# Five norms of a hybrid decoder step on Trainium2: the root of the mean square by token in three columns, spread by products with the identity

## The chip, the cores and the metric

The kernel runs on one core of one Trainium2 chip. A core has TensorE (PE, with its weight loads shown apart as PEld), VectorE (DVE), ScalarE (ACT), GpSimd (POOL) and SyncE (SP), which issues the loads. The metric is the device time of one execution in microseconds.

## The reference

One inference step of a two-layer decoder in fp32: 256 tokens of a prompt and eight sequences of eight tokens, T = 320 tokens in all, D = 1024 features. Each of the two layers is a mixer (gated DeltaNet with HGRN2 heads, then Mamba-2 SSD) and a mixture of 16 experts. Ahead of each of these four, and at the very end, the input is normalised:

```
def _rmsnorm(x, gain):
    xf = xf * lax.rsqrt(jnp.mean(xf * xf, axis=-1, keepdims=True) + EPS)
    return (xf * gain.astype(jnp.float32)).astype(x.dtype)
...
h = _rmsnorm(x, p['norm_mix'][layer]) * (1 + sc_m) + sh_m        # before the mixer
h = _rmsnorm(x, p['norm_ffn'][layer]) * (1 + sc_f) + sh_f        # before the experts
```

with the shifts and scales from a product of the conditioning vector with w_ada. The fifth norm is norm_final.

## The kernel before, in words

The residual x lies in SBUF by feature: 128 partitions, and 8 blocks (DK) of T = 320 columns, one column a token. So the mean square of a token is a sum over partitions and blocks. The five norms run in order: norm 1 ahead of layer 0's mixer, norm 2 ahead of its experts, norm 3 ahead of layer 1's mixer, norm 4 ahead of its experts, norm 5 at the end.

One norm before the change goes through three engines and back:

- ScalarE squares the eight blocks of x into SQUARES (`squares_of_x`, L1394), each as soon as VectorE has added the residual to it (in norms 2 and 4 block by block, in norms 3 and 5 four blocks at a time, in norm 1 when x has landed).
- TensorE sums them (`norm_sum`, L734): eight products with the 128x128 matrix of ones as weights and 320 moving columns, summed in one bank. Every partition of the bank then has the sums of all 320 tokens. An fp32 product is two weight loads and two matmuls in the trace, so a norm has 16 records of each.
- ScalarE takes the root of the whole bank into rs, 128x320 (`root`, L1417).
- VectorE takes the reciprocal of rs (`root_in`, L1800), and `normalise` multiplies x by it: first the 64 tokens of the sequences in all eight blocks at once (L1806), with scale and shift (L1807, L1808), then the prompt's 256 tokens block by block (L1816). Scale and shift of the prompt are shared between ScalarE (`scaled`, L1402, even blocks) and VectorE (L1813, odd blocks). The last norm has `final_norm` (L1829) instead, with rs as an operand too.

The order of the work on each engine is that of the program; engines wait for each other by semaphores. TensorE writes eight banks, four that ScalarE reads (`bank_for_act`) and four that VectorE reads (`bank_for_dve`), each four in turn. In norm 1 the conditioning stands between the sum and `normalise`: four groups of products of w_ada (L702), which ScalarE copies (L1411), TensorE turns (L716, products with 9 moving columns) and VectorE takes in (L1790). In the other norms nothing stands there. After `normalise` TensorE's next work reads h: L847 (norm 1), L1182 (norms 2 and 4, the router), L1061 (norm 3). The router (`route`) goes on with short steps, among them L1199, three products by tile of tokens.

The products of w_in and w_out are L685 (320 moving columns), those of the experts L1216 (gathering, 128 columns) and L1246 (512 columns), and their combining L1279 (320 columns).

Of the kernel before, what the change touches and what calls it, by code (L numbers as in the profile page):

```python
# [19 lines left out]
ALU = mybir.AluOpType  # L20
ACT = mybir.ActivationFunctionType
# [4 lines left out]
P = 128  # L26
D = 1024
DK = D // P
PROMPT = 256
SEQS, SEQ_LEN = 8, 8  # L30
T = PROMPT + SEQS * SEQ_LEN
C = 64
# [45 lines left out]
TILES = 3  # L78
# [95 lines left out]
def spread(ap, axis, n):  # L174

    ap = ap.unsqueeze(axis)
    shape = list(ap.shape)
    shape[axis] = n
    return ap.to_broadcast(shape)


def trunk_program(nc, a, out):
    with ExitStack() as ctx:
        def sb(name, cols, parts=P):
            return ctx.enter_context(nc.sbuf_tensor(name, [parts, cols], F32))

        def sem(name):
            return ctx.enter_context(nc.semaphore(name))
# [4 lines left out]
        x = sb("x", DK * T)  # L193
        h = sb("h", DK * T)
# [5 lines left out]
        convst = sb("convst", SXBC * SEQS * PAD)  # L200
        convnew = sb("convnew", SXBC * MODS * PAD)
        rs = sb("rs", T)
        overflow = ctx.enter_context(nc.sbuf_tensor("overflow", [1, 2], mybir.dt.int32))
        by_rank = ctx.enter_context(nc.sbuf_tensor("by_rank", [1, E], mybir.dt.int32))
        pool_cols = (nc.sbuf_usable_end - nc.sbuf_base) // 4 - 64
# [5 lines left out]
        def K(name, parts=P):  # L211
            at, n = CONST[name]
            return const[0:parts, at:at + n]

        def W(name):
            at, n = SMALL[name]
            return small[:, at:at + n]

        ones, ident = K("ones"), K("ident")
# [5 lines left out]
        eps = K("eps")  # L225
        fold = K("fold")
        one_col = ones[:, 0:1]
# [156 lines left out]
        SQUARES = HTOK[:, 0:DK * T]  # L384
# [50 lines left out]
        act_full, act_free = sem("act_full"), sem("act_free")  # L435
        dve_full, dve_free = sem("dve_full"), sem("dve_free")
# [3 lines left out]
        to_act = sem("to_act")  # L440
        to_dve = sem("to_dve")
# [28 lines left out]
        x_ready = sem("x_ready")  # L470
        squares_ready = sem("squares_ready")
        normed = sem("normed")
        h_scaled = sem("h_scaled")
        h_shifted = sem("h_shifted")
        stored = sem("stored")
# [165 lines left out]
        def _(pe):  # L641
            n = Count()

            def bank_for_act():
                i = n.n.get(id(act_full), 0)
                if i >= BANKS:
                    pe.wait_ge(act_free, n.at(act_full, 1 - BANKS))
                n.up(act_full)
                return psum[i % BANKS]
# [22 lines left out]
            def from_dve():  # L672
                pe.wait_ge(pe_from_dve, n.up(pe_from_dve))
# [22 lines left out]
            def cond_product():  # L696

                b = bank_for_act()
                for k0 in (0, 4):
                    w = next_slot().rearrange("p (k n) -> p k n", n=BANK)  # L700
                    for kk in range(4):
                        mm = pe.matmul(b[kk * STRIP:(kk + 1) * STRIP, :], cs[:, (k0 + kk) * STRIP:(k0 + kk + 1) * STRIP], w[:, kk, :],  # L702
                                       start=(k0 == 0), stop=(k0 == 4))
                    if k0 == 0:
                        mm.then_inc(weights_used, 1)
                mm.then_inc(act_full, 1)
                slot_read(act_full)
# [12 lines left out]
            def conditioning(groups):  # L720

                for i in range(len(groups)):
                    cond_product()
                    if i:
                        cond_turn()
                if groups:
                    cond_turn()

            def norm_sum():

                b = bank_for_act()
                for kk in range(DK):
                    pe.wait_ge(squares_ready, n.up(squares_ready))
                    mm = pe.matmul(b[:, 0:T], ones, SQUARES[:, kk * T:(kk + 1) * T], start=(kk == 0), stop=(kk == DK - 1))  # L734
                mm.then_inc(act_full, 1)

            def h_ready(kk):

# [603 lines left out]
            from_act()  # L1342
            for layer in range(2):
                conditioning(COND_FIRST[layer])
                if layer == 0:
                    pe.wait_ge(tails_in, 32)
                from_dve()
                if layer == 0:
                    ab()
                else:  # L1350
                    ssd()
                from_dve()
                projections(h if layer == 0 else CO1, DK if layer == 0 else SX, 2, bank_for_dve, dve_full)
                norm_sum()
                from_dve()
                experts(layer)
                norm_sum()


        @block.scalar  # L1360
        def _(act):
            n = Count()
# [15 lines left out]
            def tell(what):  # L1378

                act.sem_inc(what, 1)  # L1380
# [34 lines left out]
            def root(scale, dst=rs[:, :]):  # L1415
                b = bank()
                act.activation(dst, b[:, 0:T], ACT.Sqrt, scale=scale, bias=eps).then_inc(act_free, 1)  # L1417
                act.wait_ge(act_free, n.at(act_full))
                tell(to_dve)

# [249 lines left out]
            def experts(layer):  # L1670
# [48 lines left out]
                with act.If(act.value_load(overflow[0:1, layer:layer + 1], min_val=0, max_val=1) > 0):  # L1719
                    with act.Fori(0, E) as e:  # L1720
# [2 lines left out]
                            ins = act.activation(SIL[:, f * T:(f + 1) * T], psum[f][:, 0:T], ACT.Silu)  # L1723
                        ins.then_inc(left_silu[layer], 1)

            act.wait_ge(x_in, 16)
            squares_of_x(False)
            act.wait_ge(cond_in, 16)
            act.activation(cs[:, :], cs[:, :], ACT.Silu).then_inc(pe_from_act, 1)
            act.wait_ge(consts_in, 32)  # L1730
            for layer in range(2):
                root(1.0 / D)
                conditioning(COND_FIRST[layer])
                scaled(layer, 0)
                if layer == 0:
                    ab()
                else:
                    ssd()
                squares_of_x(True)
                root(1.0 / D)  # L1740
                scaled(layer, 24)
                experts(layer)
                squares_of_x(True)
            root(1.0 / D)


        @block.vector
        def _(dve):
            n = Count()

            def bank():
                i = n.n.get(id(dve_full), 0)
                n.up(dve_full)
                dve.wait_ge(dve_full, n.at(dve_full))
                return psum[BANKS + i % BANKS]
# [6 lines left out]
            def step(ins):  # L1762
                ins.then_inc(dve_step, 1)
                dve.wait_ge(dve_step, n.up(dve_step))

            def tell(what):

                dve.sem_inc(what, 1)  # L1768

            def done(ins, what):  # L1770
                step(ins)
                tell(what)
# [4 lines left out]
            tt, ts, stt, cp = dve.tensor_tensor, dve.tensor_scalar, dve.scalar_tensor_tensor, dve.tensor_copy  # L1777

            def v3(ap, k_):
                return ap.rearrange("p (k n) -> p k n", k=k_)  # L1780
# [16 lines left out]
            def root_in():  # L1797

                from_act()
                step(dve.reciprocal(rs[:, :], rs[:, :]))  # L1800

            def normalise(first):

                xs, hs = (v3(ap[:, :], DK)[:, :, PROMPT:T] for ap in (x, h))
                h4 = hs.rearrange("p k (b l) -> p k b l", l=SEQ_LEN)
                step(tt(hs, xs, spread(rs[:, PROMPT:T], 1, DK), ALU.mult))  # L1806
                step(tt(h4, h4, spread(modv[:, first + DK:first + 2 * DK, 1:MODS], 3, SEQ_LEN), ALU.mult))  # L1807
                tt(h4, h4, spread(modv[:, first:first + DK, 1:MODS], 3, SEQ_LEN), ALU.add).then_inc(pe_from_dve, 1)  # L1808

                def shifted(kk):  # L1810
                    hp = h[:, kk * T:kk * T + PROMPT]
                    dve.wait_ge(dve_step, n.up(dve_step))
                    ts(hp, hp, modv[:, first + DK + kk, 0:1], modv[:, first + kk, 0:1], ALU.mult, ALU.add).then_inc(h_shifted, 1)  # L1813

                for kk in range(DK):
                    ins = tt(h[:, kk * T:kk * T + PROMPT], x[:, kk * T:kk * T + PROMPT], rs[:, 0:PROMPT], ALU.mult)  # L1816
                    if kk % 2 == 0:
                        ins.then_inc(normed, 1)
                        if kk:
                            shifted(kk - 1)  # L1820
                    else:
                        ins.then_inc(dve_step, 1)
                shifted(DK - 1)

            def final_norm():

                for kk in range(DK):
                    cols = slice(kk * T, (kk + 1) * T)
                    ins = stt(h[:, cols], x[:, cols], W("norm_final")[:, kk:kk + 1], rs[:, :], ALU.mult, ALU.mult)  # L1829
                    if kk % 2:  # L1830
                        ins.then_inc(out_ready, 1)

# [547 lines left out]
            def overflow_pass(layer):  # L2380
# [29 lines left out]
                for kk in range(DK):  # L2410
                    step(residual(YACC[:, kk * T:(kk + 1) * T], kk, 40, step))

            dve.wait_ge(consts_in, 32)
            for layer in range(2):
                modv = mods[layer]
# [7 lines left out]
                for kk in range(DK):  # L2423
                    b = bank()
# [204 lines left out]
```

## Time and profile before

| | us |
|---|---|
| three timed runs, median | 1483.67 |
| lowest, highest | 1482.41, 1491.77 |
| the profiled execution, its own time | 1481.56 |
| its span in the trace | 1479.7 |
| TensorE busy | 1317.1 (89%) |
| VectorE busy | 560.7 (38%) |
| ScalarE busy | 267.5 (18%) |

All times of the trace are of the one profiled execution, in us from the span's start. The busy time of TensorE is an upper bound of what it does, since matmuls overlap. The chain of waits is followed back from the last instruction, at each step to what released it. The granted clock is the share of TensorE's full clock (2.4 GHz) that the chip allowed: 1.00 or 0.50.

### The profile page before, as it was taken

The page shows a single profiled execution, that of the slowest core. Times are in us where ns is not written, and L with a number is a line of the kernel's source. Part 1 is how long each engine was busy: PE and PEld are TensorE (multiplying, and loading weights), DVE is VectorE, ACT ScalarE, POOL GpSimd, SP SyncE. Part 2 cuts the span into 40 slices and gives each one's busy share as a digit, 9 for nine tenths or more (in the row PEclk, how much of TensorE's full clock was granted, in tenths as well). Part 3 has the DMA queues.
Part 4 walks back from the last instruction along what each step waited for, and adds up shares of the span by engine and source line. Part 5 has one row for each costly group of instructions (what it writes and reads, how often), then busy time and mean ns, then how long its engine had stood idle before and what let it go on. Part 6 is the DMA issues. An engine that isn't in the chain of part 4 may idle for free.

```text
span 1479.7 us, 19809 instructions
## 1 busy us (share of the span) xinstructions
PE 1317.1 (89%) x8104; PEld 772.3 (52%) x8104; DVE 560.7 (38%) x1296; ACT 267.5 (18%) x520; POOL 33.0 (2%) x31
## 2 busy tenths in 40 slices
PE   5988999989699999996999998778789789999995
PEld 2665777756354444443666665334456454444442
DVE  1544663452612232234544003667721522223224
ACT  2332223120211000002333112122000210100001
POOL 0000000000000000000000002110000000000000
PEclk8999999889999999998999999778799899999998
DMA  9403123487199999956233633132550099999961
GB/s 390 192 0 132 58 88 149 177 335 301 59 420 419 419 411 390 386 226 244 91 110 129 249 114 114 64 118 89 213 236 0 3 413 420 417 418 403 389 265 37
DMA packets 53135, 336.23 MB, mean 227 GB/s; under 512 B 5184, under 2 KB 5696, under 8 KB 15536
## 3 DMA queue, kind: packets, MB, share of 16 engines
q1 hardware_dynamic: 51664, 323.52, 54.8%
q0 software_dynamic: 1376, 11.36, 2.0%
q8 instruction: 69, 1.13, 0.3%
q14 instruction: 26, 0.21, 0.0%
HBM read 318.90 MB, written 15.96 MB: 226 GB/s over the span
## 4 chain that ended last, share of the span: by engine, by line
PE 80%; DVE 9%; issue 4%; DMA 3%; ACT 2%; POOL 1%; SPq 0%; DVEq 0%; ACTq 0%; PEldq 0%; POOLq 0%
PE bank L685 28%; PE bank L1246 22%; PE bank L1216 6%; PE bank L1279 5%; PE bank L702 3%; PE bank L763 2%; DVE pool L2225 1%; DMA pool<-moe_w_up_in 1%; DMA pool<-w_ada_in 1%; PE bank L716 1%; PE bank L734 1%; PE bank L1161 1%; DVE pool L2219 1%; PE bank L1090 1%; PE bank L827 1%
## 5 line engine op out<-in xcount | busy, mean ns | idle before, releaser
L685 PE MATMUL bank<-h,pool 128*128 128x320 f32 x1280 | 359.3, 440 | 10.4 <-ACT pool L1482 3.3
L1246 PE MATMUL bank<-pool 128*32 128x512 f32 (+1 forms) x2304 | 341.0, 594 | 13.8 <-PE bank L1246 6.4
L685 PEld LDWEIGHTS bank<-h,pool 128*128 128x128 f32 x1280 | 242.9, 192 | 116.7 <-issue 14.5
L1246 PEld LDWEIGHTS bank<-pool 128*32 128x32 f32 (+1 forms) x2304 | 106.8, 118 | 228.2 <-issue 214.9
L1279 PE MATMUL bank<-pool 128*128 128x320 f32 x256 | 79.4, 456 | 19.0 <-issue 12.2
L1216 PE MATMUL bank<-pool 128*128 128x128 f32 (+1 forms) x768 | 91.6, 276 | 0.0
L1216 PEld LDWEIGHTS bank<-pool 128*128 128x128 f32 (+1 forms) x768 | 88.1, 190 | 2.0
L1279 PEld LDWEIGHTS bank<-pool 128*128 128x128 f32 x256 | 48.0, 197 | 61.9 <-issue 47.2
L685 PE MATMUL bank<-pool 128*128 128x320 f32 x256 | 71.5, 443 | 5.4 <-DVEq L1768 5.0
L2345 DVE SCALAR_TENSOR_TENSOR x<-bank,mod,x 128x256 f32<-128x256 f32 x64 | 30.7, 480 | 115.6 <-PE bank L1279 115.6
L2345 DVE SCALAR_TENSOR_TENSOR x<-bank,pool,x 128x256 f32<-128x256 f32 x64 | 30.7, 479 | 112.0 <-PE bank L1279 112.0
L685 PEld LDWEIGHTS bank<-pool 128*128 128x128 f32 x256 | 49.7, 195 | 27.2 <-DVEq L1768 5.5
L1862 DVE SCALAR_TENSOR_TENSOR pool<-pool,small 128x344 f32<-128x344 f32 x108 | 62.3, 577 | 3.8
L1692 ACT ACTIVATE pool<-bank 128x512 f32<-128x512 f32 x32 | 19.1, 597 | 227.8 <-PE bank L1216 227.8
L702 PE MATMUL bank<-pool,cs 128*32 128x512 f32 x384 | 55.4, 698 | 4.3 <-DMA pool<-w_ada_in 1.7
L2360 DVE TENSOR_TENSOR pool<-bank,pool 128x512 f32<-128x512 f32 x16 | 11.1, 692 | 113.4 <-PE bank L1246 113.4
L1860 DVE TENSOR_SCALAR pool<-pool,small 128x344 f32<-128x344 f32 x36 | 14.4, 399 | 89.9 <-ACTq L1380 89.8
L1148 PE MATMUL bank<-pool 32*128 32x512 f32 x64 | 29.6, 872 | 20.9 <-DVE pool L2227 20.2
L1394 ACT ACTIVATE pool<-x 128x320 f32<-128x320 f32 x40 | 16.7, 462 | 142.6 <-DVE x L1841 115.5
L1715 ACT ACTIVATE pool<-bank 128x512 f32<-128x512 f32 x32 | 17.4, 594 | 131.8 <-PE bank L1246 131.8
L1790 DVE TENSOR_TENSOR pool<-bank,small 128x36 f32<-128x36 f32 x12 | 2.3, 196 | 89.9 <-PE bank L716 89.3
L716 PEld LDWEIGHTS bank<-const,cond 128*128 128x128 f32 x192 | 24.3, 200 | 21.9 <-ACTq L1380 11.3
(400 smaller groups left out, 1241.2 us busy)
## 6 DMA issues: line engine op xcount, KB each, us to landing
pool<-moe_w_gate_in SPq DMA_DIRECT2D x64, 1024.0 KB, 12.0
pool<-moe_w_up_in SPq DMA_DIRECT2D x64, 1024.0 KB, 14.6
pool<-moe_w_down_in SPq DMA_DIRECT2D x64, 1024.0 KB, 9.7
pool<-w_ada_in SPq DMA_DIRECT2D x48, 1024.0 KB, 8.9
pool<-ssd_w_in_in SPq DMA_DIRECT2D x20, 1024.0 KB, 6.8
pool<-ab_w_in_in SPq DMA_DIRECT2D x16, 1024.0 KB, 22.6
pool<-ssd_state_in SPq DMA_DIRECT2D x4, 2048.0 KB, 10.9
ssd_s_out<-pool SPq DMA_DIRECT2D x4, 2048.0 KB, 8.0
```

The costliest lines, as they stand in the source:

```text
L685: mm = pe.matmul(b[:, 0:T], ws[kk // 4][:, kk % 4, mt * P:(mt + 1) * P], rhs[:, kk * T:(kk + 1) * T], start=(kk == 0), stop=(kk == nk - 1))
L702: mm = pe.matmul(b[kk * STRIP:(kk + 1) * STRIP, :], cs[:, (k0 + kk) * STRIP:(k0 + kk + 1) * STRIP], w[:, kk, :], start=(k0 == 0), stop=(k0 ...
L716: mm = pe.matmul(b[:, mt * MODS:(mt + 1) * MODS], cond[:, at * BANK + mt * P:at * BANK + (mt + 1) * P], fold, start=True, stop=True)
L763: mm = pe.matmul(b[half(o), (i - first) * width:(i - first + 1) * width], lhs(i, o), rhs(i, o), start=True, stop=True)
L1148: pe.matmul(bank_for_dve()[:, :], BM[q][rows_, a_ * P:(a_ + 1) * P], XEND[q][rows_, 2 * BANK:3 * BANK], start=True, stop=True).then_inc(dv ...
L1216: mm = pe.matmul(b[:, q * P:(q + 1) * P], HTOK[0:k_, c * D + kk * P:c * D + (kk + 1) * P], OH[0:k_, c * P:(c + 1) * P], start=(c == 0 and ...
L1246: mm = pe.matmul(b[at:at + w_, :], lhs(kk0 + kk)[:, at:at + w_], ws[e][:, o_:o_ + BANK], start=(first and kk == 0), stop=(last and kk == p ...
L1279: pe.matmul(b[:, 0:T], YE[p_ % 2][:, kk * P:(kk + 1) * P], PT, start=True, stop=True).then_inc(dve_full, 1)
L1692: act.activation(XT[p_ % 2][:, i * BANK:(i + 1) * BANK], b[:, :], ACT.Copy).then_inc(act_free, 1)
L1715: act.activation(YE[p_ % 2][:, i * BANK:(i + 1) * BANK], b[:, :], ACT.Copy).then_inc(act_free, 1)
L1862: ins = stt(cv, up[:, j:j + CVW], w[:, f * TAPS + j:f * TAPS + j + 1], cv, ALU.mult, ALU.add)
L2345: stt(xk, b[:, 0:PROMPT], modv[:, 40 + kk, 0:1], xk, ALU.mult, ALU.add)
```

## The change

The sum of squares is turned round. A block's squares are now the weights, 128 (or, for the last tile of tokens, 64) columns of them at a time, and the moving operand is one column of ones: 24 products a norm, which give the sums by token, in three columns of a bank (128 tokens in each of the first two, 64 in the third). ScalarE takes the roots of these three columns in two instructions into a small buffer root_of, VectorE the reciprocal of 128x3. Then a new step on TensorE, `norm_rows`, waits for that and spreads the columns back: three products with a column of root_of, repeated 128 times, as weights and the identity as the moving operand put 1/root of every token into every partition of a bank, and `normalise` and `final_norm` read this bank where they read rs. In norm 1 `norm_rows` stands behind the conditioning. root_of is filled with ones at the start, and a semaphore roots_ready is added.

```diff
+        root_of = sb("root_of", TILES)
...
             def norm_sum():
                 b = bank_for_act()
                 for kk in range(DK):
                     pe.wait_ge(squares_ready, n.up(squares_ready))
-                    mm = pe.matmul(b[:, 0:T], ones, SQUARES[:, kk * T:(kk + 1) * T], start=(kk == 0), stop=(kk == DK - 1))
+                    for c in (0, 2, 1):
+                        at, k_ = kk * T + c * P, min(P, T - c * P)
+                        mm = pe.matmul(b[0:k_, c:c + 1], SQUARES[:, at:at + k_], one_col, start=(kk == 0 and c == 0), stop=(kk == DK - 1 and c == 1))
                 mm.then_inc(act_full, 1)
+
+            def norm_rows():
+
+                pe.wait_ge(roots_ready, n.up(roots_ready))
+                b = bank_for_dve()
+                for c in range(TILES):
+                    at, k_ = c * P, min(P, T - c * P)
+                    mm = pe.matmul(b[:, at:at + k_], root_of[0:k_, c:c + 1].to_broadcast([k_, P]), ident[0:k_, 0:k_], start=(c == 0), stop=(c == TILES - 1))
+                mm.then_inc(dve_full, 1)
...
             for layer in range(2):
                 conditioning(COND_FIRST[layer])
+                norm_rows()
                 if layer == 0:
                     pe.wait_ge(tails_in, 32)
                 from_dve()
...
                 norm_sum()
+                norm_rows()
                 from_dve()
                 experts(layer)
                 norm_sum()
+            norm_rows()
...
+            def roots_of_tokens():
+                b = bank()
+                act.activation(root_of[:, 0:2], b[:, 0:2], ACT.Sqrt, scale=1.0 / D, bias=eps)
+                act.activation(root_of[0:C, 2:3], b[0:C, 2:3], ACT.Sqrt, scale=1.0 / D, bias=eps[0:C, :]).then_inc(act_free, 1)
                 act.wait_ge(act_free, n.at(act_full))
                 tell(to_dve)
...
             def root_in():
 
                 from_act()
-                step(dve.reciprocal(rs[:, :], rs[:, :]))
+                done(dve.reciprocal(root_of[:, :], root_of[:, :]), roots_ready)
 
             def normalise(first):
 
+                rows = bank()
...
-                step(tt(hs, xs, spread(rs[:, PROMPT:T], 1, DK), ALU.mult))
+                step(tt(hs, xs, spread(rows[:, PROMPT:T], 1, DK), ALU.mult))
...
-                    ins = tt(h[:, kk * T:kk * T + PROMPT], x[:, kk * T:kk * T + PROMPT], rs[:, 0:PROMPT], ALU.mult)
+                    ins = tt(h[:, kk * T:kk * T + PROMPT], x[:, kk * T:kk * T + PROMPT], rows[:, 0:PROMPT], ALU.mult)
...
                 shifted(DK - 1)
+                dve.sem_inc(dve_free, 1)
 
             def final_norm():
 
+                rows = bank()
...
-                    ins = stt(h[:, cols], x[:, cols], W("norm_final")[:, kk:kk + 1], rs[:, :], ALU.mult, ALU.mult)
+                    ins = stt(h[:, cols], x[:, cols], W("norm_final")[:, kk:kk + 1], rows[:, 0:T], ALU.mult, ALU.mult)
```

The five calls of `root` on ScalarE become calls of `roots_of_tokens`; `root` itself stays for other norms of the mixer.

## Rows read from the trace of the kernel before

**Rows 1.** The page: shares of the chain that ended last, by engine.
```profile
PE 80%; DVE 9%; issue 4%; DMA 3%; ACT 2%; POOL 1%; SPq 0%; DVEq 0%; ACTq 0%; PEldq 0%; POOLq 0%
```

**Rows 2.** The chain of waits, norm 2: start us, us, what.
```profile
372.43 4.56 PE bank L734 x16
377.01 0.54 ACT rs L1417
...
377.69 2.17 DVE rs L1800
379.88 0.70 DVE h L1806
```

**Rows 3.** The timeline and the chain of waits, norm 3.
```profile
685.90 4.81 PE L734 MATMUL bank<-pool,const 128*128 128x320 f32 x16
...
688.29 2.43 PE bank L734 x8
...
693.54 0.70 DVE h L1806
```

**Rows 4.** The timeline, norm 1: start, us, engine, line, what.
```profile
9.29 6.97 PE L734 MATMUL bank<-pool,const 128*128 128x320 f32 x16 [9.29 <-DMA small<-small_in]
...
26.28 1.85 PE L716 MATMUL bank<-const,cond 128*128 128x9 f32 x8 [0.16 <-PE bank L702]
...
29.29 0.15 PEld L702 LDWEIGHTS bank<-pool,cs 128*32 128x32 f32 x4 [1.03 <-DMA pool<-w_ada_in]
...
31.72 1.92 PE L716 MATMUL bank<-const,cond 128*128 128x9 f32 x16 [0.19 <-PE bank L702]
...
34.30 0.69 DVE L1806 TENSOR_TENSOR h<-x,rs 128x512 f32<-128x512 f32 x1
```

**Rows 5.** The timeline, short instructions of the two routers.
```profile
388.77 0.20 ACT L1676 ACTIVATE pool<-bank 128x32 f32<-128x32 f32 x1
...
393.25 0.21 DVE L2280 TENSOR_TENSOR pool<-pool 128x48 f32<-128x48 f32 x1
393.57 0.94 PE L1199 MATMUL bank<-pool,const 128*128 128x16 f32 x6 [2.49 <-DVEq L1768]
...
1175.11 1.58 PE L1199 MATMUL bank<-pool,const 128*128 128x16 f32 x6 [2.49 <-DVEq L1768]
...
1175.62 0.17 DVE L2284 RECIPROCAL pool<-pool 128x3 f32<-128x3 f32 x1
```

**Rows 6.** Lines L1879 and L2373: ns min/median/max, first and last start.
```profile
L1879 DVE TENSOR_TENSOR h<-h,bank x8: 486/487/489, 313.6 to 333.2; 128x320 f32<-128x320 f32 x8
...
L2373 DVE TENSOR_TENSOR pool<-pool,rs x16: 491/491/493, 435.7 to 1446.8; 128x320 f32<-128x320 f32 x16
```

**Rows 7.** Stretches: length, each engine's busy us, granted clock, DMA share, GB/s.
```profile
377.00:379.20 2.20, 0.00 (x0) 0.00 (x0) 1.51 (x1) 0.53 (x1) 0.00 (x0) 1.00 0.00 0
379.50:383.10 3.60, 0.00 (x0) 0.00 (x0) 3.50 (x8) 0.64 (x2) 0.00 (x0) 0.50 0.00 0
...
261.10:266.70 5.60, 5.56 (x53) 5.16 (x53) 5.14 (x15) 0.37 (x1) 0.00 (x0) 1.00 0.90 361
266.80:271.20 4.40, 4.40 (x21) 4.17 (x20) 0.31 (x2) 0.38 (x1) 0.00 (x0) 0.50 0.00 0
...
31.70:33.70 2.00, 1.92 (x16) 1.85 (x16) 0.22 (x2) 0.50 (x1) 0.00 (x0) 1.00 0.97 401
...
34.70:41.40 6.70, 3.85 (x16) 1.45 (x16) 5.97 (x17) 2.40 (x4) 0.00 (x0) 0.50 1.02 418
...
1174.70:1181.40 6.70, 6.29 (x28) 3.38 (x28) 3.92 (x16) 0.00 (x0) 0.00 (x0) 0.50 0.00 0
406.70:413.50 6.80, 6.76 (x58) 6.64 (x59) 0.39 (x2) 0.61 (x2) 0.00 (x0) 1.00 1.01 422
```

**Rows 8.** Lines L1010 and L716, weight loads: ns min/median/max.
```profile
L1010 PEld LDWEIGHTS bank<-pool x24: 132/137/230, 261.1 to 288.6; 128*64 128x64 f32 x24
...
L716 PEld LDWEIGHTS bank<-const,cond x192: 186/192/333, 20.5 to 1185.9; 128*128 128x128 f32 x192
```

More of the change, by code:

```diff
@@ L472, in trunk_program @@
         normed = sem("normed")
+        roots_ready = sem("roots_ready")
         h_scaled = sem("h_scaled")
@@ L1417, in root @@
                 act.activation(dst, b[:, 0:T], ACT.Sqrt, scale=scale, bias=eps).then_inc(act_free, 1)
+                act.wait_ge(act_free, n.at(act_full))
+                tell(to_dve)
+            def roots_of_tokens():
+                b = bank()
+                act.activation(root_of[:, 0:2], b[:, 0:2], ACT.Sqrt, scale=1.0 / D, bias=eps)
+                act.activation(root_of[0:C, 2:3], b[0:C, 2:3], ACT.Sqrt, scale=1.0 / D, bias=eps[0:C, :]).then_inc(act_free, 1)
                 act.wait_ge(act_free, n.at(act_full))
@@ L1724, in experts @@
                         ins.then_inc(left_silu[layer], 1)
+            from_dve()
             act.wait_ge(x_in, 16)
@@ L1731, in _ @@
             for layer in range(2):
-                root(1.0 / D)
+                roots_of_tokens()
                 conditioning(COND_FIRST[layer])
@@ L1739, in _ @@
                 squares_of_x(True)
-                root(1.0 / D)
+                roots_of_tokens()
                 scaled(layer, 24)
@@ L1743, in _ @@
                 squares_of_x(True)
-            root(1.0 / D)
+            roots_of_tokens()
         @block.vector
@@ L2411, in overflow_pass @@
                     step(residual(YACC[:, kk * T:(kk + 1) * T], kk, 40, step))
+            done(dve.memset(root_of[:, :], 1.0), to_act)
             dve.wait_ge(consts_in, 32)
```

## The prediction

> **What bounds the kernel now.** The page first: in the chain that ended last TensorE holds 80% of the 1479.7 us span and VectorE 9% [rows 1]. The five norms lie on that chain where two layers of TensorE work meet: nothing else runs beside them, so each of their steps counts in full, and a microsecond lost or won in one is lost or won at the end. So the views to read are the chain of waits around each norm, and after it the granted clock of TensorE there.
>
> The norm ahead of layer 0's experts is the pattern, and the one ahead of layer 1's repeats it at 1153.88 (two in all). The 16 records of L734 take 4.56 us without a gap, since seven of the eight squares were ready long before; then come the root (0.54), the reciprocal (2.17), and at 379.88 the first product of `normalise`: 7.45 us from 372.43 [rows 2]. The norm behind layer 0's experts and the last one are a second pattern (two again): there the squares come in two halves, and L734, which starts at 685.90, is held up for the second; from 688.29, when the fifth square is ready, to `normalise` at 693.54 are 5.25 us [rows 3]. The first norm is hidden now: its sum ends at 16.26, but `normalise` starts at 34.30, behind the conditioning [rows 4].
>
> **The change part by part.** *Reciprocal and root, removed and added back small.* The reciprocal of 128x320 takes 2.15 us (2.17 on the chain); of 128x3 it takes 0.17 [rows 2, 5]: 1.98 saved. The root of 320 columns is 0.54 with its hand-over [rows 2]; in its place are two small activations, each like L1676's 0.20 [rows 5], the second partly beside the first: 0.30, so 0.24 saved. Together 2.22 us a norm, all on the path in norms 2 to 5. In norm 1 it is worth nothing, as that lies under the conditioning.
>
> *norm_rows, added.* The reciprocal must now wake TensorE, which makes three products, and VectorE waits for them. The hand-over is 0.11 (L2280 ends at 393.46, L1199 starts at 393.57 [rows 5]), the same back. Three fp32 products are six records. L1199 is six too, two tiles of 128 rows and one of 64 summed into one place: 0.94 us at full clock, 1.58 at half [rows 5]. So 1.16 in all at full clock, 1.80 at half. Behind the waiting products on TensorE's queue stands only work that needs h, so the wait blocks nobody else. The bank taken from VectorE's four is free, as its readers had ended before the root.
>
> *The operand in PSUM.* 128x320 with a bank takes 487 ns (L1879), without one 491 (L2373) [rows 6]: nothing lost. A bank read spread over eight blocks, as L1806 now does, isn't in the trace. Its bounds are nothing and its 0.70 us once more [rows 2]; I take nothing, as the plain read is nearest.
>
> *The sum by token.* Eight products of 320 moving columns become 24 with the squares as weights and one moving column. The trace shows none with one column. The nearest is L716, 9 columns: 16 records in 1.92 us, 0.120 each, weight load after weight load [rows 7]. A load of 64 columns is 55 ns shorter than one of 128 (137 against 192 ns, medians of L1010 and L716 [rows 8]), so a third of the records cost 0.065. A kk-step is 4 x 0.120 + 2 x 0.065 = 0.61, and eight are 4.9, with the last record's tail 5.0: 0.45 more than now. The low bound is 4.6 (nothing lost), the high one is 48 x 0.120 and the tail, 5.9 (the short loads save nothing). In the two-half pattern only four steps stand behind the fifth square: 2.55 against 2.43, so 0.12 more.
> The Trainium skill (TensorE: Matmul & The Clock Gate, LDWEIGHTS) speaks against this form: a weight load takes its column count over 1.2 ns, whatever streams behind it, so 24 loads of data outweigh eight of a constant. By that price, an estimate from the page, the sum would be 4.3 us; the trace has 0.120 a record instead of 0.107, and I use the trace.
>
> At full clock norms 2 and 4 thus change by 0.45 + 1.16 - 2.22 = -0.61 each, norms 3 and 5 by 0.12 + 1.16 - 2.22 = -0.94 each: -3.1 in all.
>
> **What the clock does.** This decides the sign. In norm 2 TensorE's granted clock is still 1.00 (2.4 GHz) in the idle time behind L734 until 379.2, and 0.50 (1.2 GHz) from 379.5 on, some 2.5 us after its last product [rows 7], where it costs nothing but the router's products. But the clock also falls while TensorE is busy, when its products are narrow. From 261.1 to 266.7 it was busy for 5.56 of 5.60 us, and loading weights for 5.16, with products of 9 to 128 columns: from 266.8 on the clock was 0.50, without an idle moment. And in 31.7 to 33.7 only nine-column products ran (L716, busy 1.92 of 2.00 us): 0.9 us of idleness later, at 34.7, it was 0.50, 3.0 us after the last wide product [rows 4, 7]. The new sum is 5 us of products narrower than either. Against that stand stretches of narrow work over which it held, such as 406.7 to 413.5, but those were mostly 128-column products (L1216) [rows 7].
> So I expect the clock to fall 2.5 to 5.6 us after the last wide product, that is inside the sum or just behind it. I take 3.6 us. In norms 2 and 4 that leaves 1.4 us of full-clock work, which takes as long again (at half clock L716's eight records took 1.85 us, 0.23 each [rows 4]): +1.3. norm_rows then runs at half clock, +0.64. With -0.61 that makes +1.3 each. In norms 3 and 5 the last wide product ends where L734 starts, at 685.90, so the fall comes near 689.5, with 1.3 us of the sum left: +1.25 + 0.64 - 0.94 = +0.95 each. Four norms: +4.5.
>
> *Norm 1.* Its sum took 6.97 us for 16 records, more than the 4.56 of norm 2, since it ran cold at first [rows 2, 4]. If narrow products never warm the clock, it takes 8 x (4 x 0.23 + 2 x 0.12) = 9.3 us, 2.3 more, and the conditioning's products start that much later, and cold. But one of them still waits 1.03 us for its w_ada block at 29.29 [rows 4], so transfers, not TensorE, set most of that stretch and absorb most of the delay. norm_rows itself stands behind the last conditioning turn (ends 33.64) and in front of `normalise` (34.30): 0.94 after 33.64, and 0.11 for the hand-over, is 34.69, +0.4. With some of the late start left over I take +1.0; bounds 0.4 (all absorbed) and 3.0 (the delay passes through).
>
> The sum: +4.5 + 1.0 = +5.5 us on the profiled run of 1481.56 us (span 1479.7), so 1487.1. The three timed runs had a median of 1483.67, 2.1 above that; the lowest was 1482.41, 0.9 above. With that 0.9 on top: 1488.
>
> **The rivals.** *The clock holds.* If what counts is that the engine is occupied, the sums run at full clock: -3.1 for norms 2 to 5, +0.4 for norm 1: 1478.9, with the same 0.9 on top 1480. For it: the clock held from 406.7 to 413.5, where weights were loaded for 6.64 of 6.80 us. Against it: the two falls under narrow products [rows 7]. The Trainium skill (TensorE: Matmul & The Clock Gate, Part 1) says that the gate follows how busy TensorE was and tells kernels to avoid idle gaps, not narrow products; by that reading this rival would be the forecast, and the trace at 266.8 disagrees.
>
> *The half clock reaches further.* The router stretch behind layer 1's norm, 1174.7 to 1181.4, ran wholly at 0.50, with TensorE busy for 6.29 us on the path [rows 7]; at full clock this is 3.1 us less. Layer 0's ran at full clock, as L1199's 0.94 instead of 1.58 tells [rows 5]. If moved norms bring a fall there too, it is +3.1: 1491. It can as well be won in layer 1: -3.1. This decides from whether the idle time ahead of it holds the moment of the fall, and either is possible; I give the loss its own chance, and the range covers the gain.
>
> *The whole sum is cold* (the rival that ends clearly slower). If the fall comes with the first narrow products, each of four sums takes 9.3 us, 4.3 more than at full clock: -3.1 + 4 x (4.3 + 0.64) + 1.5 = +18, 1501. It decides from a fall under 1 us after the last wide product; none in the rows comes sooner than 2.2 us behind one [rows 7]. Nearly the same would come of one-column products that don't overlap their weight loads; L716 speaks against that.
>
> *The change doesn't do what it says.* If the reciprocal's place on the path were already covered, removing it would give nothing. In norms 2 to 5 the chain runs through it each time, so this holds only for norm 1, as counted.
>
> **How the numbers follow.** Forecast 0.57 (1483 to 1493 for the bounds of the sum and of the moment of the fall), clock holds 0.23 (1476 to 1483), router stretch also cold 0.14 (1488 to 1495), whole sum cold 0.06 (1496 to 1506). The range drops the lower half of the second and the last: 1480 to 1496. About 1%, 15 us, is what a measurement of this kernel can tell from no change. Slower by over 1% is most of the last case, 0.05; faster by over 1% needs 15 us where the removed reciprocals and roots together hold 9, so 0.01; the rest is within.
>
> **What would show it.** L734 with 240 records of about 0.12 us; in norms 2 to 5 a granted clock that falls while L734 still runs; L1800 at 0.17 us; the six records of norm_rows 1.6 us long; and from the sum's start to `normalise` about 8.7 us in norms 2 and 4 instead of 7.45 in [rows 2]. Wrong would be: a clock of 1.00 over all of L734; records of one column faster than 0.10 or slower than 0.15 us; `normalise` reading a bank in more than 0.70 us at L1806; or a first projection (L847, 37.55 today) over 2 us late.

## The result: 0.57% slower, inside the range, with the norms losing twice what was forecast

The changed kernel took 1493.18 us (median of 22 runs, 1485.03 to 1505.55) against 1484.57 us (22 runs, 1479.62 to 1493.6): ratio 1.0057, 95% interval 1.0031 to 1.0082; the medians are 8.6 us apart. Forecast were 1488.0 us and +5.5 us. The profiled run of after took 1495.64 us (span 1493.9), that of before 1481.56.

The chain that ended last, shares by engine, answers to [rows 1]; the absolute loss is easier to see in the norms themselves.

```profile
PE 82%; DVE 8%; issue 4%; ACT 2%; DMA 2%; POOL 1%; SPq 0%; DVEq 0%; ACTq 0%; PEldq 0%; POOLq 0%
```

The chain of waits of after around norm 2 (start us, us, what), against [rows 2]. L738 is the sum, L1439 and L1440 the two roots, L1824 the reciprocal, L747 `norm_rows`, L1831 the first product of `normalise`.

```profile
369.65 6.87 PE bank L738 x48
376.53 0.02 issue
376.55 0.26 ACT root_of L1439
376.81 0.15 ACT root_of L1440
...
377.10 0.19 DVE root_of L1824
...
377.39 1.85 PE bank L747 x6
379.24 0.02 issue
379.26 0.70 DVE h L1831
```

The 2.17 us reciprocal has become 0.19. But the sum has grown by 2.3 us and the products of `norm_rows` are new with 1.85. From the sum's start to `normalise` are 9.61 us instead of 7.44. Norm 3, against [rows 3], where `normalise` came 7.64 us behind L734's first product; here it is 9.62 from the first one at 687.36:

```profile
687.52 6.79 PE bank L738 x48
...
695.11 1.85 PE bank L747 x6
...
696.98 0.70 DVE h L1831
```

Norms 4 and 5 took 10.11 and 9.38 us (7.44 and 7.37 before). The four together: 38.72 us against 29.89, +8.8; forecast was +4.5.

The same stretch by windows (start:end, length, busy us and count of PE, PEld, DVE, ACT and POOL, granted clock, DMA share, GB/s), against [rows 7]:

```profile
369.65:374.35 4.70, 4.70 (x38) 4.52 (x38) 0.65 (x3) 0.47 (x1) 0.00 (x0) 1.00 0.01 3
374.40:376.50 2.10, 2.10 (x11) 1.98 (x10) 0.00 (x0) 0.00 (x0) 0.00 (x0) 0.50 0.00 0
377.35:379.25 1.90, 1.84 (x6) 1.43 (x6) 0.00 (x0) 0.00 (x0) 0.00 (x0) 0.50 0.00 0
```

TensorE was busy for all of the 4.70 us, and at their end the granted clock fell from 2.4 to 1.2 GHz (1.00 to 0.50), within the sum. Before, it fell 7.0 us behind that start, under the reciprocal. In the four norms of after it fell 4.69, 4.42, 4.01 and 4.82 us behind the sum's start. While it was still up, 38 records took 4.70 us: 0.124 each, where the forecast's step of 0.61 us for six means 0.102.

Norm 1, timeline of after, against [rows 4]:

```profile
9.28 10.08 PE L738 MATMUL bank<-const,pool 128*128 128x1 f32 x48 [9.28 <-DMA small<-small_in]
...
19.29 3.62 PE L704 MATMUL bank<-pool,cs 128*32 128x512 f32 x16
...
31.33 1.92 PE L718 MATMUL bank<-const,cond 128*128 128x9 f32 x16 [0.18 <-PE bank L704]
...
33.10 1.05 PE L747 MATMUL bank<-const,root_of 128*128 128x128 f32 x6
...
34.27 0.69 DVE L1831 TENSOR_TENSOR h<-x,bank 128x512 f32<-128x512 f32 x1 [0.40 <-PE bank L747]
```

The sum is 3.1 us longer and the conditioning starts cold, that is at half clock (16 records in 3.62 us, 1.93 once the clock has risen at 22.8). None of this reaches `normalise`: 34.27 against 34.30.

Behind norm 2, against [rows 5, 7], the router's first products also run cold. The lines are of after's timeline, then of before's:

```profile
387.37 1.36 PE L1201 MATMUL bank<-pool 128*128 128x16 f32 x6 [0.57 <-ACTq L1396]
388.67 4.16 PE L1207 MATMUL bank<-const,h 128*128 128x128 f32 x24
```

```profile
387.47 0.84 PE L1188 MATMUL bank<-pool 128*128 128x16 f32 x6 [0.57 <-ACTq L1380]
388.24 2.84 PE L1194 MATMUL bank<-const,h 128*128 128x128 f32 x24
```

**Where the 14.2 us between the two spans went.** I take the distance from each sum's start to the next. Norm 1 to 2: 363.1 before, 360.4 after (-2.8, conditioning and mixer; here the executions scatter, see below). Norm 2 to 3: +4.2, of which the norm is 2.2 and the cold router 2.1. Norm 3 to 4: +6.9, the norm 2.0; behind it the first projections and convolutions ran at half clock until 712.3, 20.5 us in all against 6.8 before (a second trace, e11 below, lost 3.7 us less here). Norm 4 to 5: +3.8, the norm 2.7. Norm 5 to the end: +2.0, all of it the norm. So the norms are +8.8 and what stands behind them +8.1.

### The profile page after: what moved, and what is told of

It reads as the page before. It is cut to its first block, busy times and chain, and to the rows that moved or that the text cites. A ratio compares the mean times of both kernels' runs of the same rounds, so it can differ in the third digit from the quotient of the medians.

```text
span 1493.9 us, 20211 instructions
## 1 busy us (share of the span) xinstructions
PE 1344.0 (90%) x8294; PEld 805.1 (54%) x8294; DVE 551.0 (37%) x1297; ACT 267.1 (18%) x525; POOL 33.0 (2%) x31
## 4 chain that ended last, share of the span: by engine, by line
PE 82%; DVE 8%; issue 4%; ACT 2%; DMA 2%; POOL 1%; SPq 0%; DVEq 0%; ACTq 0%; PEldq 0%; POOLq 0%
PE bank L687 28%; PE bank L1259 22%; PE bank L1229 6%; PE bank L1292 5%; PE bank L704 3%; PE bank L738 3%; PE bank L776 2%; DVE pool L2252 1%; DMA pool<-moe_w_up_in 1%; PE bank L718 1%; PE bank L1174 1%; DVE pool L2246 1%; PE bank L1103 1%; PE bank L816 1%; PE bank L1195 1%
## 5 line engine op out<-in xcount | busy, mean ns | idle before, releaser
L687 PE MATMUL bank<-h,pool 128*128 128x320 f32 x1280 | 368.0, 448 | 10.1 <-ACT pool L1505 3.3
L687 PEld LDWEIGHTS bank<-h,pool 128*128 128x128 f32 x1280 | 247.9, 196 | 120.9 <-issue 21.2
L704 PE MATMUL bank<-pool,cs 128*32 128x512 f32 x384 | 50.4, 645 | 2.7 <-PE bank L687 1.5
L1887 DVE TENSOR_SCALAR pool<-pool,small 128x344 f32<-128x344 f32 x36 | 14.4, 400 | 93.7 <-ACTq L1396 93.7
L1161 PE MATMUL bank<-pool 32*128 32x512 f32 x64 | 29.9, 887 | 20.7 <-DVE pool L2254 20.0
L738 PE MATMUL bank<-const,pool 128*128 128x1 f32 (+1 forms) x240 | 37.9, 271 | 9.9 <-DMA small<-small_in 9.3
L738 PEld LDWEIGHTS bank<-const,pool 128*128 128x128 f32 (+1 forms) x240 | 36.7, 213 | 12.4 <-DMA small<-small_in 9.3
```

What stands on the lines that cost most here:

```text
L687: mm = pe.matmul(b[:, 0:T], ws[kk // 4][:, kk % 4, mt * P:(mt + 1) * P], rhs[:, kk * T:(kk + 1) * T], start=(kk == 0), stop=(kk == nk - 1))
L738: mm = pe.matmul(b[0:k_, c:c + 1], SQUARES[:, at:at + k_], one_col, start=(kk == 0 and c == 0), stop=(kk == DK - 1 and c == 1))
L1161: pe.matmul(bank_for_dve()[:, :], BM[q][rows_, a_ * P:(a_ + 1) * P], XEND[q][rows_, 2 * BANK:3 * BANK], start=True, stop=True).then_inc(dv ...
```

## The experiments

A norm's length is always that from the first product of its sum to `normalise`; before has 7.44, 7.64, 7.44 and 7.37 us for norms 2 to 5.

**Does the narrow sum bring the clock down?** The changed kernel with 128 moving columns of ones in place of one, the weight loads the same:

```
-  mm = pe.matmul(b[0:k_, c:c + 1], SQUARES[:, at:at + k_], one_col, ...)
+  mm = pe.matmul(b[0:k_, c * P:(c + 1) * P], SQUARES[:, at:at + k_], ones, ...)
```

The two roots read one of the 128 equal columns of each tile.

> The changed kernel with 128 moving columns of ones instead of one in the sum by token (the same 24 weight loads a norm; each sum stands 128 times in the bank and the root reads one of them). Theory (the granted clock falls inside the sum because one moving column is too narrow, and the norms run to 9.4 to 10.1 us each from the sum's start to normalise): the weight loads set the pace at full clock, so 128 columns cost nothing; the clock stays 1.00 over the sum and norm_rows; the sum takes 5.9 to 6.0 us and each of norms 2 to 5 some 7.9 us, 1.5 to 2.2 less than in the changed kernel and 0.3 to 0.6 more than before. Time: 6 to 9 us below the changed kernel, near the kernel before (ratio 0.999 to 1.003). Rival (the clock falls for another reason, such as the weight loads themselves, or it costs little and the pace of the loads is the whole loss): the clock still falls over the sum, each norm stays at 9.4 us or more, and the ratio stays at 1.005 or above.

1501.15 us, ratio 1.0111 (1.0068 to 1.0154). The windows view over its sum of norm 2:

```profile
373.80:382.00 8.20, 8.14 (x48) 5.77 (x48) 0.70 (x3) 0.47 (x1) 0.00 (x0) 1.00 0.01 2
```

In norms 2 to 5 the clock was 1.00 over every sum and `norm_rows` (1.07 us). That half of the theory holds: the same loads with wider products keep it up. They did not raise it, though: in norm 1, which starts at half clock, the sum ran for 14.56 us (0.303 a record, against 0.172 in norm 2) and the clock rose only at 26.9, 3.0 us behind its end. But the sum of norm 2 is 8.27 us long, not 5.9: the loads are busy for only 5.77 of 8.20 us, so something holds them up that the forecast did not have, and the time is a miss (0.999 to 1.003 was expected). Norms 2 to 5 took 40.7 us, and norm 1's sum 14.56, which put its `normalise` at 38.62. By the starts of the single loads the gaps sit where a load of 64 columns follows one of 128, or the other way about: 0.31 us there. In the changed kernel itself they are 0.207 and 0.151 there, where neighbours of 128 columns stand 0.112 apart and of 64 columns 0.055.

**Is it the change of width?** The third tile taken as the last 128 tokens, overlapping the second, so that all 48 loads have 128 columns; one root instruction instead of two, and the third product of `norm_rows` takes the upper 64 partitions:

```
-  at, k_ = kk * T + c * P, min(P, T - c * P)
+  at = kk * T + min(c * P, T - P)
...
-  act.activation(root_of[:, 0:2], ...); act.activation(root_of[0:C, 2:3], ...)
+  act.activation(root_of[:, :], b[:, 0:TILES], ACT.Sqrt, ...)
```

> The changed kernel with a third tile of tokens of 128 columns that overlaps the second (tokens 192 to 319), so that all weight loads of the sum are 128 columns wide, and one root instruction for the three columns; one moving column as before. In the changed kernel's trace a step of the sum takes 0.742 us at full clock: 0.11 from one load to the next of the same width, but 0.207 and 0.151 at the two places where the width changes from 128 to 64 and back. Theory (it is the change of width that costs, about 0.14 us a step net of the shorter loads): a step takes 6 x 0.11 = 0.67 us and the sum 0.6 us less at full clock, up to 1.2 less at half; with the single root some 0.7 to 1.0 us less for each of norms 2 to 5, and a time 3 to 4 us below the changed kernel. The clock still falls inside the sum. Rival (the gaps belong to the order or to the waits for the squares, not to the width): the step stays at 0.74 us.

1486.97 us, ratio 1.003 (0.9997 to 1.0063), which is 4 us less than with the whole change, as expected, though the two intervals overlap. Norms 8.73, 8.59, 10.09 and 8.54 us, 35.9 together, 2.8 less than after. Windows in norm 2:

```profile
369.87:374.50 4.63, 4.63 (x42) 4.63 (x42) 0.61 (x3) 0.47 (x1) 0.00 (x0) 1.00 0.01 4
374.60:375.95 1.35, 1.35 (x7) 1.30 (x7) 0.00 (x0) 0.00 (x0) 0.00 (x0) 0.50 0.00 0
```

42 records in 4.63 us, 0.110 each, against 38 in 4.70: more columns loaded, and faster. The loads now run without a gap. The clock falls where it did, 4.67 us behind the start (3.2 to 4.7 in the four norms).

**Both at once**, all loads even, 128 moving columns:

> Both edits of the two runs ahead: 128 moving columns and all loads of 128 columns, one root instruction. Theory (clock and width are two separate losses and add up): a sum of 5.4 us at a granted clock of 1.00, norm_rows at full clock, 7.1 to 7.3 us from the sum's start to normalise in norms 2 and 4 against 7.45 before and 9.6 to 10.1 in the changed kernel; time 9 to 11 us below the changed kernel and 0 to 2 below the kernel before (ratio 0.998 to 1.001). Rival (one of them hides the other): no better than the better of the two alone.

1486.88 us, ratio 1.0015 (0.9988 to 1.0042). Norm 2, the window of the sum and then the timeline:

```profile
378.83:384.40 5.57, 5.57 (x48) 5.41 (x48) 0.65 (x3) 0.47 (x1) 0.00 (x0) 1.00 0.01 3
```

```profile
378.83 5.60 PE L738 MATMUL bank<-const,pool 128*128 128x128 f32 x48 [0.30 <-PE bank L687]
...
384.47 0.26 ACT L1439 ACTIVATE root_of<-bank,const 128x3 f32<-128x3 f32 x1 [4.45 <-PE bank L738]
384.88 0.18 DVE L1823 RECIPROCAL root_of<-root_of 128x3 f32<-128x3 f32 x1 [5.37 <-ACTq L1396]
...
385.16 1.07 PE L747 MATMUL bank<-const,root_of 128*128 128x128 f32 x6 [0.73 <-DVEq L1791]
386.27 0.69 DVE L1830 TENSOR_TENSOR h<-x,bank 128x512 f32<-128x512 f32 x1 [1.22 <-PE bank L747]
```

Norms 7.44, 7.30, 7.44 and 7.29, 29.5 together, 0.4 less than before. With both causes gone the loss in norms 2 to 5 is gone, and what is left of the gain is 0.1 us a norm. In norm 1 two products waited for w_ada blocks, the clock fell at 27.4, and the last turns and `norm_rows` ran cold: `normalise` at 37.88, +3.6.

**Was the reciprocal on the path at all?** The kernel before with each reciprocal made three times:

```
+  for _ in range(3):
       step(dve.reciprocal(rs[:, :], rs[:, :]))
```

> The kernel before with the reciprocal of 128x320 done three times in a row in each of the five norms (the third gives what the first gave). Theory (the reciprocal lies on the path in norms 2 to 5 and is hidden in norm 1, so what the change removed was worth its 2.0 us each): +4 x 2 x 2.17 = +17.4 us on the kernel before, ratio 1.0117 (1.009 to 1.014). Rival (part of it was covered by something, and the change removed less than it seems): clearly less than +15 us, under 1.010.

1505.19 us, ratio 1.0141 (1.0098 to 1.0184), just above the expected 1.014. Norms 2 to 5 took 47.55 us, +17.7, while norm 1's `normalise` stood still at 34.10. Its chain:

```profile
379.30 2.17 DVE rs L1801
381.47 0.02 issue
381.49 2.16 DVE rs L1801
383.66 0.02 issue
383.68 2.16 DVE rs L1801
385.84 0.02 issue
385.87 0.70 DVE h L1807
```

So what the change removes was fully on the path. Its span is 22.3 us longer than before's, 4.6 more than the norms; 3.2 of this lie between norms 2 and 3. There, in the router, this kernel has a second stretch of half clock, which before (1.00 from 386.2 on) has not:

```profile
399.60:406.30 6.70, 6.47 (x28) 3.38 (x28) 3.96 (x15) 0.00 (x0) 0.00 (x0) 0.50 0.01 2
```

It still has the old form of the norm, so part of the loss behind a norm comes with a longer norm of any form.

**Norm by norm.** The kernel before with norm 1 alone in the new form, and the complement:

```
+  BY_TOKEN = (0,)            # e6: (1, 2, 3, 4)
...
+  if i not in BY_TOKEN: (the form of before)
```

> The kernel before, with norm 1 alone in the changed form. My forecast had +1.0 us for norm 1, because its three products norm_rows stand in line between the last turn of the conditioning and normalise: normalise would start at 35.3 us. The theory after the first traces: what norm 1 does is set by when the conditioning's products leave the clock high, and the profile after had normalise at 34.27 against 34.30, so 34.3 here and a ratio of 1.000 (0.998 to 1.002). Norms 2 to 5 are the old ones and should measure 29.9 us together in both theories. If the ratio came out at 1.003 or more, part of the loss of the whole change would lie in norm 1.

1484.31 us, ratio 1.0007 (0.9979 to 1.0035); `normalise` at 34.91, norms 2 to 5 29.93 us. Nothing measurable lies in norm 1. The place of its `normalise` moves from trace to trace by more than that: with the old form it stood at 34.30, 33.74 (next run) and 35.48 (e9 below).

> The complement: norm 1 as before, norms 2 to 5 in the changed form. If the loss is theirs, their stretches from the sum to normalise measure 38 to 39 us together against 29.9, normalise of norm 1 starts at 34.3, and the ratio is that of the whole change, 1.006 (1.003 to 1.008). If norm 1 carried part of the loss, the ratio is 1.003 or less.

1499.71 us, ratio 1.0126 (1.0087 to 1.0164), from four runs only, 1490.91 to 1503.57; the whole change's own runs lie as far apart. Norms 9.43, 9.82, 10.15 and 9.38, 38.8 together: the loss is theirs. That the ratio lies above the whole change's (1.0031 to 1.0082) was not expected; its trace, of the fastest of the four, doesn't show why, and four runs don't settle it.

**The order of the tiles.** The changed kernel with 8 changes of width a sum instead of 16 (the expectation miscounts them as 7), nothing else:

```
-  for c in (0, 2, 1):
+  for c in ((0, 1, 2), (2, 1, 0))[kk % 2]:
```

> The changed kernel with the three tiles of each square taken in the order 0, 1, 2 for even and 2, 1, 0 for odd kk: the same 24 products with the same widths, half as many places at which the width of a load changes (7 of 64 to 128 or back instead of 16). If the change of width costs the time (0.207 and 0.151 us where neighbours of one width stand 0.112 and 0.055 apart), a step of the sum is 0.65 us at full clock instead of 0.74, and the sum 5.9 to 6.2 us instead of 6.9, norms 2 to 5 together 35.5 to 36.5 us instead of 38.7, ratio to before 1.004. If the price belongs to the 64-wide load itself, wherever it stands, the sum stays at 6.9 us and the norms at 38.7.

1492.68 us, ratio 1.0059 (1.0032 to 1.0086). Norms 9.28, 8.56, 9.09 and 7.96, 34.9 together, 3.8 less than after. The sum of its norm 5, which lay at full clock to the end, by windows:

```profile
1479.49:1484.77 5.28, 5.27 (x49) 5.06 (x47) 1.24 (x5) 2.83 (x5) 0.00 (x0) 1.00 0.01 3
```

48 records in 5.28 us, 0.66 a step, against 0.65 expected and 0.74 in after. The rival, a price of the 64-column load wherever it stands, is out. Yet the run is no faster than after. In its trace norm 2 to 3 took 320.3 us (313.5 before, 317.7 after), with the clock down for longer in the router, and norm 1 to 2 369.7.

**The best form, and what remains.** Norm 1 as before, norms 2 to 5 as in e3_both:

> The one version that could beat both: norm 1 as before; norms 2 to 5 by token, with 128 moving columns (the clock stays up), three tiles of 128 tokens that overlap (no change of width) and one root instruction. By the traces of e3_both norms 2 to 5 take 29.5 us against 29.9 before, and norm 1 is back at 34.3 instead of 37.9: together 0.4 us less than before, a ratio of 0.9997 (0.998 to 1.001), which is no difference that can be measured. A rival: e3_both measured +0.15 % with norm 1 at +3.6 us, so without that it would come to 0.999; if it is 1.0015 or more, something outside the norms costs time.

1487.1 us, ratio 1.0037 (1.0018 to 1.0056): a miss. The norms were as expected (29.47 us, clock 1.00 throughout), norm 3 to 4 1.1 us longer, norm 4 to 5 and the end as before, but norm 2 to 3 took 318.0 us instead of 313.5. Windows behind norm 2, in e8 and then in e3, the same part of the router and the conditioning:

```profile
394.90:401.60 6.70, 6.37 (x30) 2.65 (x33) 4.52 (x14) 0.60 (x1) 0.00 (x0) 0.50 0.00 0
```

```profile
400.50:408.00 7.50, 6.84 (x61) 3.26 (x64) 5.95 (x21) 1.19 (x2) 0.00 (x0) 1.00 0.10 14
```

A second stretch of half clock, 22.2 us behind the sum's start, which neither before nor e3 has. e1, e2, e4, e6 and e7 have one too, 24.2 to 25.6 us behind theirs. Is that chance from run to run?

> The kernel before once more, for a second trace. Open is why e8_warm_even_2_to_5 took 0.37 % more where its norms were 0.4 us shorter: its trace lost 4.2 us between norm 2 and the residuals of the experts, with a second stretch of half clock 22.2 us behind the start of norm 2's sum that the first trace of before has not. Theory: where the clock falls in the router and the turns of the conditioning is chance from run to run. Then a second trace of before differs from the first by 1 to 6 us in the same stretches (start of norm 1 to norm 2 363.1 us, norm 2 to norm 3 313.5, norm 3 to norm 4 468.0, norm 4 to norm 5 309.4), while the norms themselves stay within 0.2 us (29.9 together). Rival: before is steady there, all four stretches within 0.5 us, and the 4.2 us belong to the form of the norm.

1480.18 us. Norm 2 to 3 313.3, 3 to 4 468.1, 4 to 5 309.6 us (before: 313.5, 468.0, 309.4); norm 1 to 2 361.7 against 363.1, and norm 1's `normalise` at 35.48 against 34.30. So in two traces before is steady from norm 2 on, as the rival had it. The rival's other half, that the 4.2 us belong to the form of the norm, does not follow: e4 has the old form and the second stretch, e3 the new form and none. Norms 30.07 us together.

> e8_warm_even_2_to_5 once more. If the 4.5 us behind norm 2 were chance, norm 2 to norm 3 takes 313.5 to 318 us here and the ratio may lie anywhere from 1.000 to 1.005; if they belong to the form, it is 318 again and the ratio 1.003 to 1.005. The norms themselves again 29.5 us.

1487.86 us, ratio 1.0012 (0.9977 to 1.0048). Again 318.3 us from norm 2 to 3, again the half clock there:

```profile
395.00:401.60 6.60, 6.27 (x28) 2.58 (x32) 4.41 (x14) 0.60 (x1) 0.00 (x0) 0.50 0.00 0
```

It belongs to this kernel. The intervals of its two ratios overlap; neither is under 1 at the middle, so no version was found that beats the kernel before.

> The changed kernel once more, beside the two others on one chip. Its norms 2 to 5 take 38 to 39 us together again, with the clock down 4.0 to 5.1 us behind the start of each sum; ratio 1.006 (1.003 to 1.009). If the stretch behind norm 2 (317.7 us from sum to sum in the first trace) came out at 315.6, that is 313.5 plus the norm's 2.1, its further 2.1 us in the router were chance; at 317 or more in three traces of the changed form, they belong to it.

1491.83 us, ratio 1.0048 (1.001 to 1.0085). Norms 9.62, 9.87, 10.11 and 9.37, 39.0 together; the clock fell 4.66, 4.15, 4.01 and 4.87 us behind the sums' starts. Norm 2 to 3 317.9 us: with e6's 318.3 the third time, so the cold router behind norm 2 comes with the change (2.1, 2.3 and 2.8 us beyond the norm). Norm 3 to 4 took 471.2, not 474.9: of the 4.9 us lost there in the first trace, 3.7 were that execution's.

## Why the prediction was right, and where its sizes were off

*The mechanism was right.* Everything the change removes was on the path (e4_three_reciprocals), and the clock falls within the sum, by its one-column products: with 128 moving columns it holds (e1_wide_moving, e3_both). The forecast had the fall 3.6 us behind the last wide product, with 2.5 to 5.6 as bounds; it was 4.0 to 4.8 us behind the sum's start, which follows that product by 0.1 to 0.3. In all five traces with one-column sums in norms 2 to 5 the falls lie 3.2 to 5.6 us behind the start. The 3.6 was a choice among three observed falls, and one of them is no clean case: of the 53 records before the fall at 266.8, 32 have 128 moving columns, with weights of 64 rows or 64 columns. The Trainium skill (TensorE: Matmul & The Clock Gate, Part 1) has the gate follow how busy TensorE was; here it was busy, as the profile counts it, for 4.70 of 4.70 us, and the rival that rested on that reading is refuted.

*The clock does not decide the sign.* The forecast had it so, with -0.61 us for norm 2 at full clock. Put together from this case's figures at full clock, norm 2 would take 5.95 for the sum, 0.88 from there to `norm_rows` and 1.09 for these: an estimate of 7.9 us, still 0.5 over the 7.44 before. And with even loads, but the clock falling, the four norms still took 35.9 us against 29.9 before (e2_even_loads). By these two figures either loss alone outweighs the gain; without both, 0.4 us of it are left (e3_both).

*The step of the sum was mis-sized.* This is the term that failed: 0.61 us for six records, from four loads of 0.120 and two of 0.065. It is 0.742: three gaps of 0.11 from load to load, and one each of 0.207, 0.055 and 0.151. The forecast priced each load by its own width and knew no price for going from one width to the other, which e2_even_loads and e7_turned_order show. At full clock the 48 records would take 48 x 0.124 = 5.95 us, 1.4 more than L734's 4.56 and not 0.45: the high bound of 5.9, reached for a reason the forecast did not have. With the clock's share the four sums took 6.7 to 7.4 us, against 6.3 forecast.

*The two-half pattern is no shelter.* Norms 3 and 5 were to lose 0.95 and lost 2.0 each. Four steps were to be done when the fifth square came, 2.39 us behind the start [rows 3]. At 0.742 they take 2.97, so from the first step on the sum never waits, and all of its growth counts.

*norm_rows and the small steps.* 1.84 us at half clock, 1.05 to 1.07 at full, against 1.58 and 0.94: its products have 128 and 64 columns, L1199's 16. Roots and reciprocal saved 2.1 us for 2.22. The end of the sum to `normalise` took 2.75 us in norm 2 (2.91 before), forecast 2.49.

*Norm 2 as a sum:* +1.4 and +0.9 for the sum (its size, its clock), -2.1, and 1.98 for `norm_rows` with its hand-over: about +2.2; measured 9.61 - 7.44 = 2.17. Forecast were +0.45, +1.3, -2.2 and +1.8.

*The operand in PSUM* cost nothing, as taken: L1831 has 0.69 us as L1806 had. All 240 records of the sums are in the trace.

*Norm 1* was put at +1.0 and gave nothing (e5_norm1_only, ratio 1.0007). The late start of 3.1 us was absorbed whole, but only half of it by the transfers that the forecast named. TensorE stood idle for 2.4 us within the conditioning before and for 0.7 after, since the w_ada blocks were there when it came. The rest is the clock: before, it was at 0.50 from 24.4 to 31.2, after at 1.00 from 22.8 to 36.4, and TensorE's own work there fell from 15.1 to 13.2 us. The wait of 1.03 us at 29.29 that the forecast took as its sign is one of the weight loads, while the products beside it ran on.

*The half clock reaches further* was a rival with 0.14; in part it came true. The router behind norm 2 loses 2.1 to 2.8 us in three traces of three. It was priced at 3.1. By e4 (3.2 us there) it needs no change of form, only a longer norm.

*The total.* By the traces it is +14.2 us, of which the forecast had 5.5: the norms took 4.3 more, the stretches behind them 8.1, and norm 1 with what follows it 3.8 less. The medians are only 8.6 apart, since the profiled run of before lies 3.0 below its median and that of after 2.5 above its own. The second traces of the two kernels (spans 1478.4 and 1490.0) differ by 11.6. That the time fell into the range is in part luck: the stretch from norm 1 to norm 2, which was to lose 1.0, came out 2.8 shorter in this pair of traces, and it scatters from 358.6 to 369.7 over all of them. And of the 5.2 us between 1488 and 1493.2, 2.1 are the baseline: the median of before is 1484.57 in 22 runs, where the forecast started from 1482.5.

*Open:* what decides the place of the later falls. e8 and e3 have the same code from norm 2 on and start it at 372.65 and 378.83 us; one pays 4.5 us in the router in two traces, the other nothing. No run moved that start on purpose, and no trace here says why the same half clock comes back at the same place in one kernel.

## What to carry to other kernels

Before a slow VectorE step between two TensorE stages is traded for products, price the clock too: here some 4 to 5 us of one-column products brought it down under the work that followed, where before an idle stretch had hidden the fall. Give a chain of weight loads one width, even if tiles overlap and columns are loaded twice. And where the clock falls and rises as often as here, expect a local gain of some tenths of a microsecond to be decided by a stretch that the edit does not touch.

## What the hardware showed that was not expected

- Consecutive weight loads: 0.112 us apart for 128 columns, 0.055 for 64, but 0.207 and 0.151 where the width changes, and 0.31 there when 128 columns stream behind each load.
- With 128 moving columns behind each even load the 48 records of a sum took 5.52 to 5.60 us; with one column they stood 0.110 apart at full clock, 5.3 in all: the wide products were nearly free, and kept the clock up.
- What kept the clock up did not always raise it. In norm 1, which starts at half clock, the rise came at 13.7 us with wide products and even loads (e3), but at 22.4 to 24.6 with one-column products, 3.1 to 5.6 us behind their end, and at 26.9 in e1, where wide products had filled 14.4 of 14.4 us.
- The spread between executions goes with the clock in most kernels (in e3's 12 runs it doesn't). Of before's 23 runs beside e1, the fastest (span 1473.3) had a mean granted clock of 0.944 and the slowest (1491.1) 0.934; of after's 22 the ends are 1483.3 at 0.936 and 1503.8 at 0.925.
